# Row block sums on VectorE, later down products, and down products that alternate with the next pass's products in a feed-forward block

## The diff under test

Four things change. The row block sums of the input (`sum_x`) go from GpSimd to VectorE; in exchange GpSimd makes the first weight block sums of the up side (`sum_slots(pool, 0, 0, 1, ...)`) for the first group. The order of the high and low halves of the input at both entries is rearranged to match. In the second pass each down product comes one or more products later. At the change of pass, the eight down products of the last group no longer run by themselves but among the products of the second pass's first group (`downs == "change"`); in that group and in the very last one the low halves of the down weights (`low_down`) are made at s = 1, k = 5 instead of at the group's end (`block`).

```diff
@@ -679,7 +679,7 @@
             if p == 0:
                 where = [(0, k) for k in range(3, 7)] + [(1, k) for k in range(4)]
             else:
-                where = [(0, 2), (0, 3), (0, 4), (0, 5), (0, 6), (0, 6), (1, 0), (1, 1), (1, 2), (1, 3)]
+                where = [(0, 3), (0, 4), (0, 5), (0, 6), (1, 0), (1, 0), (1, 1), (1, 2), (1, 3), (1, 3)]
             return [m for m, at in enumerate(where) if at == (s, k)]
 
         def fill_bank(n):
@@ -1193,7 +1193,7 @@
                 else:
                     pe.wait_ge(w_split, products_to(p, i, s, k))
                 if first and s == 0:
-                    pe.wait_ge(x_lo_ready, (3, 3, 4, 5, 5, 6, 7)[k])
+                    pe.wait_ge(x_lo_ready, (2, 2, 3, 4, 5, 6, 7)[k])
                     if k < 4:
                         pe.wait_ge(x1_added, 15 + k)
                     elif k == 4:
@@ -1258,13 +1258,13 @@
                         down(0, m, m - 1 if m >= 2 else None, 4, 2)
             with pe.Fori(2, NG) as i:
                 group(0, i)
-            for m in range(DOWNS[0]):
-                down(0, m, downs_to(0, NG - 1, m - 1), quarters_to(0, NG, 0), 2 * NG)
             for s in range(2):
                 for k in range(7):
                     if s == 0:
                         pe.wait_ge(x_lo_ready, (9, 9, 10, 11, 12, 13, 14)[k])
                     product(1, 0, s, k, False)
+                    for m in downs_after(0, s, k):
+                        down(0, m, downs_to(0, NG - 1, m - 1), quarters_to(0, NG, 0), 2 * NG)
             with pe.Fori(1, NG) as i:
                 group(1, i)
             for m in range(DOWNS[1]):
@@ -1471,19 +1471,19 @@
                 if j >= 2:
                     act.wait_ge(xt2_ready, 2 * (j - 1))
                 square(j, x1[:, j], xs2[j % 2], NT + j, sq2_done)
-                for k in {1: (0, 1), 3: (2,), 5: (3, 4), 6: (5, 6)}.get(j, ()):
+                for k in {0: (0, 1), 1: (2,), 3: (3, 4), 4: (5, 6)}.get(j, ()):
                     first_slot(k)
                 if j == 5:
                     act.wait_ge(xg2_ready, 8)
                     high_x(0, 0)
+                    high_x(0, 4)
+                if j == 6:
                     act.wait_ge(x_sum, 1)
                     high_x(0, 1)
-                if j == 6:
-                    high_x(0, 4)
-                if j == 7:
                     act.wait_ge(x_sum, 2)
                     high_x(0, 2)
                     high_x(0, 5)
+                if j == 7:
                     act.wait_ge(x_sum, 3)
                     high_x(0, 3)
             act.wait_ge(x_sum, 4)
@@ -1521,12 +1521,12 @@
                                 act.wait_ge(part_added, fours_to(p, i, 0, k + 1))
                             part = parts[0][k][:, 0:n]
                             act.activation(part, part, ACT.Silu).then_inc(silu_done, 1)
-                        if s == 1 and k in (4, 5):
-                            if k == 4:
-                                act.wait_ge(down_loaded, i * 32 + (352 * p + 32))
-                                if not first:
-                                    act.wait_ge(down_ready, downs_to(p, i, 0))
-                            act.copy(dn_hi[:, k - 4], down_raw[:, k - 4]).then_inc(dn_hi_ready, 1)
+                        if s == 1 and k == 4:
+                            act.wait_ge(down_loaded, i * 32 + (352 * p + 32))
+                            if not first:
+                                act.wait_ge(down_ready, downs_to(p, i, 0))
+                            for t in range(2):
+                                act.copy(dn_hi[:, t], down_raw[:, t]).then_inc(dn_hi_ready, 1)
                         if last and s == 0 and 1 <= k <= 4:
                             if k == 1:
                                 act.wait_ge(w_split, products_to(p, i, 0, 6))
@@ -1546,9 +1546,9 @@
             for k in (0, 1):
                 high_x(1, k)
             act.wait_ge(x_sum, 7)
+            high_x(1, 3)
+            act.wait_ge(x_sum, 8)
             high_x(1, 6)
-            act.wait_ge(x_sum, 8)
-            high_x(1, 3)
             act.wait_ge(product_ready, products_to(0, NG - 1, 1, 6))
             for k in (4, 5):
                 high_x(1, k)
@@ -1795,29 +1795,45 @@
                 part = x1[0:n, j, 512 * half:512 * half + 512]
                 dve.tensor_tensor(part, bank(t % 4, 512, n), part, ALU.add).then_inc(x1_added, 1)
 
+            def sum_x(p, k, a, b):
+
+                dve.tensor_tensor(x_set(p, k)[2], a, b, ALU.subtract).then_inc(x_sum, 1)
+
+            b11, b12, b22, b21 = (x_set(0, k)[2] for k in (0, 1, 4, 5))
+            t2 = x_set(0, 2)[2]
             dve.wait_ge(out_added, len(OUT))
             for j in range(NT - 1):
                 for half in range(2):
                     add_half(j, half)
+                for k in {1: (0,), 2: (1,), 3: (2,), 4: (3, 4), 5: (5,), 6: (6,)}.get(j, ()):
+                    low_slot(0, k, k + 1)
+                if j == 5:
+                    dve.wait_ge(xg2_ready, 8)
+                    sum_x(0, 1, b12, b11)
+                if j == 6:
+                    dve.wait_ge(x_sum, 1)
+                    sum_x(0, 2, b22, b12)
+                if j == 7:
+                    dve.wait_ge(mix_ready, 2 * NT - 2)
+                    dve.wait_ge(x_sum, 2)
+                    sum_x(0, 3, t2, b11)
+                    low_x(0, 0, 1, 3)
                 scale_rows(j, x1[:, j], xs2[j % 2], rstd2_ready, NT + j, xs2_ready)
                 if j:
                     for t in (2 * j - 2, 2 * j - 1):
                         gain_below(t)
-                for k in {1: (0,), 2: (1,), 4: (2,), 6: (3, 4), 7: (5, 6)}.get(j, ()):
-                    low_slot(0, k, k + 1)
                 if j == 6:
-                    low_x(0, 1, 2, 2)
-                if j == 7:
-                    low_x(0, 4, 3, 2)
-            low_x(0, 0, 3, 3)
+                    low_x(0, 1, 3, 2)
+            sum_x(0, 6, b21, t2)
+            low_x(0, 2, 4, 4)
             add_half(NT - 1, 0)
-            low_x(0, 2, 4, 4)
+            low_x(0, 3, 6, 4)
             add_half(NT - 1, 1)
-            low_x(0, 3, 6, 4)
             for t in (2 * NT - 4, 2 * NT - 3):
                 gain_below(t)
+            low_x(0, 4, 2, 2)
+            low_x(0, 5, 5, 4)
             scale_rows(NT - 1, x1[:, NT - 1], xs2[(NT - 1) % 2], rstd2_ready, 2 * NT - 1, xs2_ready)
-            low_x(0, 5, 6, 4)
             low_x(0, 6, 7, 4)
             for t in (2 * NT - 2, 2 * NT - 1):
                 gain_below(t)
@@ -1859,7 +1875,7 @@
                     dve.wait_ge(part_joined, done + 2)
                     dve.tensor_tensor(t5, t5, t7, ALU.add).then_inc(part_joined, 1)
 
-            def group(p, i, downs, last, first=False, to=None):
+            def group(p, i, downs, last, first=False, to=None, block=False):
 
 
                 n = PASS_COLS[p]
@@ -1887,7 +1903,7 @@
                     refill = not (last and s == 1)
                     into = (p, i) if s == 0 else to
                     for k in range(7):
-                        if k == 0 and refill:
+                        if k == 0 and refill and not (first and s == 0):
                             sum_slots(dve, *into, 1 - s, (0, 1, 2))
                         if k == 2:
                             dve.wait_ge(part_copied, triples_to(p, i, s, 1))
@@ -1912,11 +1928,16 @@
                         if k == 2 and refill:
                             sum_slots(dve, *into, 1 - s, (3,))
                         if downs:
-                            for m in downs_after(p, s, k):
-                                if downs == "first":
+                            for m in downs_after(0 if downs == "change" else p, s, k):
+                                if downs == "change":
+                                    add_down(0, m, downs_to(0, NG - 1, m + 1), downs_to(0, NG - 2, m + 1))
+                                elif downs == "first":
                                     add_down(p, m, downs_to(p, i, m - DOWNS[p] + 1), None)
                                 else:
                                     add_down(p, m, downs_to(p, i, m - DOWNS[p] + 1), downs_to(p, i, m - 2 * DOWNS[p] + 1))
+                        if block and s == 1 and k == 5:
+                            for t in range(2):
+                                low_down(t)
                         if last and s == 1 and k < 4:
                             final(k)
                     if s == 0:
@@ -1927,8 +1948,9 @@
                     low_slot(0, 5, slots_to(p, i, 1, 5))
                 for q in (2, 3):
                     low_h(p, i, q)
-                for t in range(2):
-                    low_down(t)
+                if not block:
+                    for t in range(2):
+                        low_down(t)
                 if not last:
                     low_slot(0, 6, slots_to(p, i, 1, 6))
 
@@ -1943,22 +1965,30 @@
 
             group(0, 0, "", False, True, (0, 1))
```

(61 more changed lines are left out.)

## The computation

```
h = rms_norm(x) @ w_in ; x = x + concat[A, B, C, D] @ w_out
xn = rms_norm(x, norm_ffn_g)
gate = xn @ w_gate ; up = xn @ w_up
x = x + (silu(gate) * up) @ w_down
y = rms_norm(x, final_norm_g)
```

## The kernel as it stood

| | |
|---|---|
| median of 3 runs | 1499.76 us (1495.79 to 1501.68) |
| the profiled execution | 1500.58 us, span 1498.8 us |
| TensorE (PE) busy | 1415.8 us, 94% |
| VectorE (DVE) busy | 1055.4 us, 70% |
| ScalarE (ACT) busy | 686.6 us, 46% |
| GpSimd (POOL) busy | 279.2 us, 19% |
| chain that ended last | PE 70%, DVE 20%, issue 5% |

### One profiled run, no edit

One profiled execution on the slowest core, in us unless ns is written; L12 is line 12 of the kernel. 1 busy time (PEld: TensorE's weight loads), 2 busy tenths in 40 slices (PEclk: granted clock), 3 DMA queues, 4 the chain that ended last, 5 costly groups with the idle time before them and its releaser, 6 DMA issues.

```text
span 1498.8 us, 27711 instructions
## 1 busy us (share of the span) xinstructions
PE 1415.8 (94%) x9390; PEld 1237.5 (83%) x9390; DVE 1055.4 (70%) x2049; ACT 686.6 (46%) x1604; POOL 279.2 (19%) x422
## 2 busy tenths in 40 slices
PE   5999999999999989998899999999799999999995
PEld 4988887787888867776899999999698888888884
DVE  6335754665625245447998899999998888888886
ACT  4223445555546675533544454444444444444443
POOL 6224654543422112223100000001100000000011
PEclk8999999999999999999999999999999999999998
DMA  5321102100021013021233222323122222222212
GB/s 177 112 71 46 29 16 75 42 17 15 15 74 34 28 52 148 1 71 56 69 101 112 84 84 89 129 89 112 57 89 89 91 91 89 84 84 84 84 65 96
DMA packets 93657, 110.62 MB, mean 74 GB/s; under 512 B 6023, under 2 KB 83368, under 8 KB 93564
## 3 DMA queue, kind: packets, MB, share of 16 engines
q1 hardware_dynamic: 93580, 109.61, 22.5%
HBM read 98.66 MB, written 10.77 MB: 73 GB/s over the span
## 4 chain that ended last, share of the span: by engine, by line
PE 70%; DVE 20%; issue 5%; ACT 2%; POOL 2%; DVEq 1%; DMA 0%; SPq 0%; POOLq 0%; ACTq 0%
PE acc L906 19%; PE acc L908 17%; PE acc L907 17%; PE acc L1053 6%; DVE w_lo L1782 4%; PE acc L1077 3%; DVE dn_lo L1883 3%; PE acc L1115 3%; PE acc L1099 2%; DVE part L1879 2%; DVE h_lo L1838 1%; DVE w_raw L648 1%; DVE part L1869 1%; DVE x L1832 1%; DVE w_sum L648 1%
## 5 line engine op out<-in xcount | busy, mean ns | idle before, releaser
L906 PE MATMUL acc<-ohi,w_hi 128*128 128x256 f32 (+1 forms) x1056 | 306.5, 290 | 8.6 <-issue 4.6
L908 PE MATMUL acc<-ohi,w_lo 128*128 128x256 f32 (+1 forms) x1056 | 306.3, 290 | 0.0
L907 PE MATMUL acc<-olo,w_hi 128*128 128x288 f32 (+1 forms) x880 | 256.6, 292 | 0.0
L906 PEld LDWEIGHTS acc<-ohi,w_hi 128*128 128x128 f32 x1056 | 201.8, 191 | 15.4 <-issue 9.0
L908 PEld LDWEIGHTS acc<-ohi,w_lo 128*128 128x128 f32 x1056 | 201.7, 191 | 0.0
L1832 DVE TENSOR_TENSOR x<-acc,x 128x512 f32<-128x512 f32 x198 | 136.1, 688 | 54.2 <-PE acc L908 51.0
L907 PEld LDWEIGHTS acc<-olo,w_hi 128*128 128x128 f32 x880 | 168.1, 191 | 5.3
L906 PE MATMUL acc<-dn_hi,h_hi 128*128 128x512 f32 x352 | 143.3, 407 | 30.6 <-DVE dn_lo L1883 28.7
L1454 ACT CAST w_hi<-w_sum 128x512 fp32r<-128x512 f32 x129 | 80.5, 624 | 179.6 <-DVE w_sum L648 89.7
L1454 ACT CAST w_hi<-w_raw 128x512 fp32r<-128x512 f32 x172 | 107.0, 623 | 79.0 <-PE acc L908 78.8
L906 PE MATMUL acc<-xhi,win_hi 128*128 128x384 f32 (+1 forms) x384 | 133.8, 349 | 6.7 <-POOL xlo L2007 3.6
(11 more groups left out here) (246 smaller groups left out, 3359.1 us busy)
## 6 DMA issues: line engine op xcount, KB each, us to landing
w_raw<-in_w_gate_dram SPq DMA_DIRECT2D x22, 1024.0 KB, 7.7
w_raw<-in_w_up_dram SPq DMA_DIRECT2D x22, 1024.0 KB, 5.3
down_raw<-in_w_down_dram SPq DMA_DIRECT2D x44, 512.0 KB, 4.0
win_raw<-in_w_in_dram SPq DMA_DIRECT2D x22, 512.0 KB, 3.9
x_in<-in_x_prompt_dram SPq DMA_DIRECT2D x8, 512.0 KB, 6.8
wo_raw<-in_w_out_dram SPq DMA_DIRECT2D x8, 512.0 KB, 4.1
x<-in_x_prompt_dram SPq DMA_DIRECT2D x8, 512.0 KB, 4.5
out_dram<-x SPq DMA_DIRECT2D x8, 512.0 KB, 2.6
```

The costliest lines, as they stand in the source:

```text
L906: pe.matmul(out, a_hi, b_hi, start=first, stop=False)
L907: pe.matmul(out, a_hi, b_lo, start=False, stop=False)
L908: return pe.matmul(out, a_lo, b_hi, start=False, stop=last)
```

## Measured

Change in run time: -0.85%.

The changed kernel takes 1485.56 us (median of 5 runs, 1483.28 to 1489.02), the kernel before 1499.76 us (also 5 runs, 1495.70 to 1501.94); its ratio to the kernel before is 0.9915, 95% interval 0.9889 to 0.9942, a gain of 8.7 to 16.6 us. The profiled execution spans 1481.5 us, 17.3 us less than the one before.

What follows compares the result with a forecast made beforehand. TensorE was taken to bound the feed-forward half, with only its waits to be won. Second pass -13, entry -5, change of pass +5.5 and end -1 summed to -13.5 us, giving 1486 us, range 1477 to 1496.

Steps and rivals of the forecast that it cites:

- The second pass: Second pass: first down product follows one more product (about 1.6 us), so TensorE's wait for down-weight casts vanishes, about -13 us.
- The rival: Second pass: VectorE lags through its first group, paired down products wait for adds, costing the 13 us; about 1501 us.
- The change of pass: Between passes: nothing runs until second-pass inputs 1 and 0 are ready; near 14.6 us waiting replaces 9.1, about +5.5 us.
- The entry: Entry of the feed-forward half: sums leave GpSimd, low halves come earlier, last tile's transposes still wait; about -5 us.
- the 4.0 us wait: One of two TensorE waits at the feed-forward half's entry, 4.0 us, expected to go.
- the one of 4.6 us: The other TensorE wait at the feed-forward half's entry, 4.6 us, of which little was expected to go.
- The end: End of the kernel: down casts come one step earlier, about -1 us.

## Looking back

### Why the prediction was right

The changed kernel is 14.2 us faster by the medians, 1485.56 us, where 1486 us were forecast, and the main cause is the later places of the second pass's down products: each comes one or more products later in TensorE's order, and ten waits of 1.4 us are gone. With these places alone changed, the kernel before goes from 1498.96 to 1483.86 us; with them alone put back, the changed kernel takes 1499.92 us.

**The second pass: forecast -13 us, measured -13.5 us.** The step forecast was that TensorE is free 1.4 us before VectorE has cast the low half of the down weights, and that one product more, 1.6 us, covers that. It held. In the timeline of the changed kernel the casts end 0.2 us before the first down product of a group starts (1137.19 + 2.35 = 1139.54 against 1139.77):

```profile
1137.19 2.35 DVE L1899 TENSOR_TENSOR dn_lo<-down_raw,dn_hi 128x1024 fp32r<-128x1024 f32 x2
1139.77 0.49 PE L906 MATMUL acc<-dn_hi,h_hi 128*128 128x512 f32 x1
```

The margin is thin, but it suffices: between 1100 and 1452 us TensorE has no wait in the changed kernel. The ten groups of the second pass take 353.65 instead of 367.18 us, and 367.33 with the old places put back.

**The rival: VectorE falls behind and the paired down products wait for their adds.** It did not happen. VectorE's busy share rises (from 86% to 88% between 1100 and 1445 us), but no add is waited for in the second pass, neither in the changed kernel nor with the later places alone.

**The change of pass: forecast +5.5 us, measured +6.6 us.** The prediction counted what stands between the last product and TensorE's next work: 6.1 us for the rest of VectorE's group, a row block sum, three high casts on ScalarE, then two low casts with a sum between them. The chain was right link by link. In the timeline of the changed kernel VectorE makes the second row block sum at 1053.60 us, 6.0 us after the last product; ScalarE casts three high halves behind it; VectorE waits 3.32 us for them, makes a low half, a sum and another low half, and TensorE, idle since 1047.6 us, starts at 1062.42:

```profile
1053.60 1.35 DVE L1800 TENSOR_TENSOR raw_below<-raw_below 128x1152 f32<-128x1152 f32 x1
1054.98 3.26 ACT L1467 CAST ohi<-raw_below 128x1152 fp32r<-128x1152 f32 x3 [3.41 <-DVE raw_below L1800]
1058.27 1.36 DVE L1789 TENSOR_TENSOR olo<-raw_below,ohi 128x1152 fp32r<-128x1152 f32 x1 [3.32 <-ACT ohi L1467]
1059.55 1.35 DVE L1800 TENSOR_TENSOR raw_below<-raw_below 128x1152 f32<-128x1152 f32 x1
1061.00 1.36 DVE L1789 TENSOR_TENSOR olo<-raw_below,ohi 128x1152 fp32r<-128x1152 f32 x1
1062.42 0.61 PE L906 MATMUL acc<-ohi,w_hi 128*128 128x288 f32 x1 [14.85 <-DVE olo L1789]
```

14.6 us of waiting were forecast, and 14.85 came, in place of 9.1. The rest of VectorE's group takes 6.0 us here and 9.6 us in the kernel before, where GpSimd's sums hold VectorE up; the 6.1 us were right, but the prediction did not give this reason. Its sum left out TensorE's clock. Slices of three microseconds of this stretch (us, busy us and matmuls of TensorE, of its weight loads and of the other engines, granted clock, DMA share and GB/s):

```profile
1047.00:1050.00 3.00, 0.56 (x5) 0.36 (x4) 3.00 (x4) 2.02 (x5) 0.00 (x0) 1.00 0.00 0
1050.00:1053.00 3.00, 0.00 (x0) 0.00 (x0) 3.00 (x10) 0.74 (x2) 0.00 (x0) 0.61 0.48 147
...
1065.00:1068.00 3.00, 3.00 (x15) 3.00 (x15) 3.00 (x4) 2.74 (x4) 0.00 (x0) 0.55 0.00 0
1068.00:1071.00 3.00, 3.00 (x25) 3.00 (x24) 2.97 (x4) 0.60 (x2) 0.00 (x0) 1.00 0.02 5
```

The granted clock falls to half, 1.2 GHz, within the idle time and is back at 2.4 GHz only by 1068 us: 15 matmuls in three microseconds, then 25. By slices of one microsecond TensorE works for 5.3 us at the lower clock after the wait (1062.42 to about 1067.7 us), in the kernel before for 3.0 us (1065.44 to about 1068.4 us). By an estimate from these, 2.3 us more at half the clock cost some 1.1 us. That is about what turned 5.8 us of longer wait into 6.6 us, though no experiment takes the clock by itself.

Two things make this cost. Without the alternation, but with everything else, the change of pass, counted from the casts of the down weights in the first pass's last group to those in the second pass's first, takes 45.65 us instead of 50.46: TensorE then starts with down products after 4.3 us. With the sums back on GpSimd, and the alternation kept, it takes 48.23 us. Beside the 43.89 us of before, the changed kernel without the alternation is 1.8 us longer and the one with its sums on GpSimd 4.3 us; the two add up to nearly the 6.6 us.

**The entry: forecast -5 us, measured -3.1 us.** This is the term of the sum that was most mis-sized. It said that the 4.0 us wait would go and little of the one of 4.6 us; both went, though which edit of the entry took them away was not tried. But the last tile's transposes, which stand behind the second product, now wait 5.96 us for the tile's scaling. Counted from the first tile's transposes, the first product starts at 45.3 instead of 51.0 us, the third at 55.4 instead of 56.9: most of the head start is lost. The prediction named these transposes and priced their wait too low. And a wait it did not name came: the first row block sum of the second pass was put on VectorE right behind the second group, and in the next group a down product waits 1.50 us for an add.

```profile
706.35 1.11 PE L921 MATMUL acc<-ident,xs_even 64*128 64x64 f32 x8 [5.96 <-DVE xs_even L1582]
...
772.49 0.50 PE L906 MATMUL acc<-dn_hi,h_hi 128*128 128x512 f32 x1 [1.50 <-DVE x L1848]
```

With the second pass's sums on GpSimd the wait of 1.50 us is gone (no wait for an add is above 0.2 us) and the entry, from the first tile's transposes to the third group, takes 136.29 instead of 138.30 us; 1.2 us of this lie in the third group. Two profiles with the entry of the kernel before differ by 1.1 us (141.41 and 142.53), so the term is known to no better than that.

**The end: forecast -1 us, measured -1.5 us.** The wait before the last down products fell from 5.4 to 4.3 us. In the last group of each pass (not in the second pass's first) the low down weights are now cast before the last products are joined, which fits, but was not tried alone. Kernels that are alike there differ by up to 1.1 us in this stretch, so the half microsecond means nothing.

The forecast of the total came out closer than its terms: -13.5 us were forecast, and by the profiles the changed part gained 11.6 us, with the entry 1.9 us and the change of pass 1.1 us worse than forecast. That the medians differ by 14.2 us, so near to the forecast, is in part luck: the runs of either kernel spread over 6 us, and the unchanged part ahead of the feed-forward half alone was 5.7 us shorter in the profile after.

### What to carry to other kernels

Where an engine waits a little in every round of a loop for one late operand, count how much the work that could come first takes, and move the consumer behind just that much: here one product of 1.6 us for a wait of 1.4 us, ten times over, was worth the whole gain. Before alternating two kinds of work, ask whether both are ready: here one kind had a long preparation, and keeping the other whole in front of it was 4.8 us better, even with its adds badly placed behind that preparation in VectorE's program order. Before moving small sums to a less loaded engine, look whether the two engines hold each other up while they run: three sums on GpSimd delayed VectorE by 6.3 us here, where VectorE makes each in 1.35 us.

### What the runs showed of the hardware

A GpSimd subtraction of two SBUF operands (128x1152, 2.65 to 2.95 us) holds up a VectorE operation with two SBUF operands for as long as it runs: with the second pass's sums on GpSimd, 0.41 us became 2.79, 0.68 became 3.07 and 2.24, each ending 0.3 to 0.6 us after GpSimd's (VectorE's from 1039.88, 1043.80 and 1049.73 us, GpSimd's from 1039.72, 1042.54 and 1049.59 us). A VectorE operation that reads one operand from PSUM, in the middle of such a sum (1043.47 us), took its usual 0.41 us. The Trainium skill, "SBUF — State Buffer", section "Who interferes with whom", states that a VectorE instruction with two SBUF inputs contends with a GpSimd instruction that reads SBUF, and that one with at most one SBUF input, outside its two-port modes, does not; the trace agrees on both, by the rows named here.

The same code ahead of the changed part took between 651.3 and 657.8 us in six profiles, and TensorE's granted clock goes with it. From 260 to 280 us of the span it was 0.83 in the two profiles of 657.4 and 657.8 us, 0.91 in the one of 654.6 us and 1.00 in the three of 651.3 to 652.1 us; from 20 to 40 us it was 0.73 and 0.74 in the two longest and 1.00 in the others. TensorE has gaps there in each of them (16.4 of 20 us busy from 20 to 40 us, 18.0 to 18.8 from 260 to 280). So a difference of two spans had to be cut at that point before it could be put down to the change.
